# w_down by seven products of halves, with the sums of f made in the up stage

**Trace summary.** The page is one execution under the profiler, slowest core; times in us unless marked ns, Lnnn a source line. Parts: engine busy times, 40 slices in busy tenths (PEclk is TensorE's granted clock), DMA queues, the critical chain, the costliest instruction groups (busy, mean ns, idle before and its releaser), DMA issues.

```text
span 1849.0 us, 23075 instructions
## 1 busy us (share of the span) xinstructions
PE 1783.6 (96%) x8596; PEld 1484.4 (80%) x8596; DVE 906.2 (49%) x1515; ACT 719.3 (39%) x1295; POOL 917.0 (50%) x718
## 2 busy tenths in 40 slices
PE   8999999999999999999989999999999999999996
PEld 6788887888888777888867888778888888788884
DVE  6213312535444475545455535655455554656447
ACT  6434434333433224545451113744444544211222
POOL 6788754211212542323323375777677766343343
PEclk9999999999999999999999999999999999999998
DMA  5434324213122569223334343223222322754432
GB/s 171 122 103 125 108 88 149 72 55 86 52 92 69 165 208 299 87 80 97 97 114 141 133 182 132 74 85 99 83 77 73 99 80 70 265 190 169 160 103 91
DMA packets 202525, 219.39 MB, mean 119 GB/s; under 512 B 22381, under 2 KB 145437, under 8 KB 202413
## 3 DMA queue, kind: packets, MB, share of 16 engines
q1 hardware_dynamic: 164350, 144.76, 25.3%
q10 hardware_dynamic: 38064, 73.15, 11.2%
HBM read 159.14 MB, written 58.74 MB: 118 GB/s over the span
## 4 chain that ended last, share of the span: by engine, by line
PE 85%; DVE 5%; POOL 3%; ACT 2%; DMA 2%; issue 2%; SPq 1%; ACTq 0%; DVEq 0%; POOLq 0%
PE psum_all L1055 24%; PE psum_all L1057 24%; PE psum_all L1056 24%; PE psum_all L1376 1%; PE psum_all L1392 1%; PE psum_all L1394 1%; PE psum_all L1393 1%; DMA ga_st<-d_sga 1%; DVE pT_lo L1576 1%; PE psum_all L1119 1%; PE psum_all L1123 1%; POOL xs L867 1%; PE psum_all L1090 1%; PE psum_all L1121 1%; PE psum_all L1364 1%
## 5 line engine op out<-in xcount | busy, mean ns | idle before, releaser
L928 POOL CAST w_hi<-w_raw 128x512 fp32r<-128x512 f32 (+4 forms) x104 | 93.1, 895 | 495.2 <-PE psum_all L1057 462.4
L930 POOL TENSOR_TENSOR w_lo<-w_raw,w_hi 128x512 fp32r<-128x512 f32 (+4 forms) x104 | 213.2, 2050 | 8.5
L1055 PE MATMUL psum_all<-xT_hi,w_hi 128*128 128x512 f32 (+1 forms) x456 | 182.3, 400 | 7.5 <-POOL w_lo L864 3.3
L1057 PE MATMUL psum_all<-xT_hi,w_lo 128*128 128x512 f32 (+1 forms) x456 | 179.1, 393 | 0.0
L1056 PE MATMUL psum_all<-xT_lo,w_hi 128*128 128x512 f32 (+1 forms) x456 | 179.1, 393 | 0.0
L1055 PE MATMUL psum_all<-t_hi,w_hi 128*128 128x512 f32 x352 | 137.3, 390 | 2.8 <-DVE psum_all L2190 2.3
L1057 PE MATMUL psum_all<-t_hi,w_lo 128*128 128x512 f32 x352 | 137.0, 389 | 0.0
L1056 PE MATMUL psum_all<-t_lo,w_hi 128*128 128x512 f32 x352 | 137.0, 389 | 0.0
L990 POOL TENSOR_TENSOR w_lo<-s_sb,w_hi 128x512 fp32r<-128x512 f32 x88 | 112.8, 1294 | 43.9 <-ACT w_hi L2777 43.9
L944 POOL TENSOR_SCALAR p_sb<-p_sb,small 128x128 f32<-128x128 f32 (+3 forms) x64 | 48.0, 751 | 171.6 <-DVE small L1954 171.5
L990 POOL TENSOR_TENSOR w_lo<-w_raw,w_hi 128x512 fp32r<-128x512 f32 x66 | 84.8, 1287 | 57.9 <-ACT w_hi L2777 57.7
(11 more groups left out here) (536 smaller groups left out, 4873.0 us busy)
## 6 DMA issues: line engine op xcount, KB each, us to landing
w_raw<-in_w_up_dram SPq DMA_DIRECT2D x44, 512.0 KB, 4.1
f_raw<-d_f SPq DMA_DIRECT2D x44, 512.0 KB, 3.5
w_raw<-in_w_in_dram SPq DMA_DIRECT2D x36, 512.0 KB, 4.7
d_f<-up_g SPq DMA_DIRECT2D x44, 256.0 KB, 3.2
w_raw<-in_w_down_dram SPq DMA_DIRECT2D x22, 512.0 KB, 4.5
w_raw<-in_w_out_dram SPq DMA_DIRECT2D x8, 1024.0 KB, 5.1
x_tok<-in_x_dram SPq DMA_DIRECT2D x8, 512.0 KB, 6.7
d_sga<-x_st ACTq DMA_DIRECT2D x16, 256.0 KB, 2.0
```

The costliest lines, as they stand in the source:

```text
L928: wc.done(nc.gpsimd.tensor_copy(w_hi[b][:, w], src[:, w]))
L930: low = nc.gpsimd.tensor_tensor(w_lo[b][:, w], src[:, w], w_hi[b][:, w].bitcast(F32), ALU.subtract)
L1055: pe.matmul(out_ap, ah, bh, start=start and i == 0, stop=False, skip_group_check=more)
L1057: last = pe.matmul(out_ap, al, bh, start=False, stop=stop and i == len(terms) - 1, skip_group_check=more)
```

**Timings so far.**

| what | before |
|---|---|
| median of 3 runs (lowest to highest) | 1853.4 us (1850.56 to 1854.05) |
| the profiled execution, its span | 1850.84 us, 1849.0 us |
| TensorE busy | 1783.6 us (96%) |
| VectorE busy | 906.2 us (49%) |
| ScalarE busy | 719.3 us (39%) |
| GpSimd busy | 917.0 us (50%) |
| granted TensorE clock, mean | 0.993 |

**Task.**

```python
h = _layernorm(DN_ALPHA * h + mixed, ln1_g[l], ln1_b[l])
u = h @ w_up[l]                       # 1024 x 5632
u = lax.conv_general_dilated(u, conv_w[l]..., padding=[(2, 0)], ...) + conv_b[l]   # causal, 3 taps
u_gate, u_val = u[..., :D_FF], u[..., D_FF:]
f = (jax.nn.silu(u_gate) * u_val) @ w_down[l]      # 2816 x 1024
h = _layernorm(DN_ALPHA * h + f, ln2_g[l], ln2_b[l])
```

**Change tried.** The product with w_down is made of seven products of halves, too: tokens, inner axis and columns are each taken as two halves, and each of the seven products has 11 steps of 4 token tiles (77 steps in all, three matmuls for each tile). The three sums of f and one difference are made on VectorE at the end of each up pair (`f_sums`); all seven operands of the pair are stored after that, and the down stage loads each of its 77 operands from DRAM. The sums of w_down are made in the down stage, three by VectorE, two by GpSimd; halves of w_down are loaded whole. Low parts of both operands of the down stage are made on VectorE, high parts on ScalarE. The residual's gain, bias and factor alpha (`h_affine`) are applied in up pairs 1 to 8, by way of DRAM. `u2_sb` takes over the buffer of `p1_sb`, and the sum S4 of w_up that of A12. PSUM tiles of finished products are added to two quarters of the result where two need them.

```diff
-        d_f = dram("d_f", [FT, P, S])
+        d_f = dram("d_f", [7, FT // 2, P, HALF])
+        d_hz = dram("d_hz", [S, D])
...
-        u2_sb = [r(f"u2_sb{u}", [P, HALF]) for u in range(2)]
+        u2_sb = p1_sb
...
+        s4_sb = [w_raw[u][:, HALF:2 * HALF] for u in range(2)]
...
+        NK = FT // 2
+        DN_STEPS = 7 * NK
+        AR, AL = 5, 6
+        wd_all = [put("wd11", (P, NK, HALF), 32, F32, A0), put("wd12", (P, NK, HALF), 0, F32, A0), put("wd21", (P, NK, HALF), 24),
+                  put("wd22_near", (P, 8, HALF), 56), put("wd22_far", (P, 3, HALF), 80)]
+        wd11, wd12, wd21 = [[w[:, m, :] for m in range(NK)] for w in wd_all[0:3]]
+        wd22 = [wd_all[3][:, m, :] if m < 8 else wd_all[4][:, m - 8, :] for m in range(NK)]
+        fa_raw = [put(f"fa_raw{i}", (P, HALF), 54 + 2 * i, F32, A0) for i in range(AR)]
+        fa = [[put(f"fa{i}{p}", (P, HALF), 4 * i + 2 * j, F32R) for j, p in enumerate("hl")] for i in range(AL)]
+        wt2 = [put("wt2_0", (P, HALF), 30, F32, A0), put("wt2_1", (P, HALF), 54), put("wt2_2", (P, HALF), 12, F32, W0), put("wt2_3", (P, HALF), 14, F32, W0)]
...
+        f_sum = [put(f"f_sum{i}", (P, HALF), 72 + 2 * i) for i in range(3)]
...
+        DN = ("A11", "S2", "A12", "S3", "S1", "A22", "S4")
+        DN_X, DN_Y = (0, 4, 3, 7), (1, 5, 2, 6)
...
+        DN0 = XPRODUCTS + PRODUCTS
+        DN_AT = {}
+
+        def dn_at(step, *what):
+
+            DN_AT.setdefault(step, []).append(what)
+
+        for m in range(NK):
+            dn_at(5 + m // 2 if m < 6 else 2 + m, "t1", m)
+        for m in range(NK):
+            dn_at(9 + m // 2 if m < 4 else 9 + m, "t2", m)
+        for t in range(4):
+            for what, step in (("A11", 17), ("S2", 27), ("A12", 38), ("S3", 49), ("S1", 60)):
+                dn_at(step + t, what, t)
+        for m in range(NK):
+            dn_at(36 + m, "t4", m)
+        DN_SUMS = [what for step in range(DN_STEPS) for what in DN_AT.get(step, ()) if what[0] in ("t1", "t2", "t4")]
+        DN_EV = ("A11", "S2", "A12", "S3", "S1", "A22", "S4")
+
+        def dn_sum(what, m):
+
+            return sm["u_sum"], 6 * (XPAIRS + PAIRS) + DN_SUMS.index((what, m)) + 1
+
+        def dn_w(g):
+
+            p, m = divmod(g, NK)
+            return (wd11[m], wt2[m % 4], wd21[m], wd12[m], wd11[m], wd21[m], wd22[m])[p][:, :]
...
-            def f_store(m, u, half):
-                sp.wait_ge(sm["f_ok"], 4 * m + 2 * u + (half if m < PAIRS - 1 else 1 - half) + 1)
-                sp.dma_start(d_f[2 * m + u, :, half * HALF:(half + 1) * HALF], up_g[u][half][:, :]).then_inc(f_out[u], 16)
-
-            def f_load(q):
-                sp.dma_start(f_raw[q % 8][:, :], d_f[q % FT]).then_inc(tile_in[q % 8], 16)
+            def f_store(m):
+                sp.wait_ge(sm["f_sums"], m + 1)
+                for what, src, landed in (("A11", up_g[0][0], f_out[0]), ("S3", up_g[0][1], f_out[0]), ("A12", up_g[1][0], f_out[1]),
+                                          ("A22", up_g[1][1], f_out[1]), ("S1", f_sum[0], s_out), ("S2", f_sum[1], s_out), ("S4", f_sum[2], s_out)):
+                    sp.dma_start(d_f[DN.index(what), m], src[:, :]).then_inc(landed, 16)
+
+            def fa_load(g):
+                if g >= AR:
+                    sp.wait_ge(sm["fs_lo"], g - AR + 1)
+                p, m = divmod(g, NK)
+                sp.dma_start(fa_raw[g % AR][:, :], d_f[p, m]).then_inc(tile_in[g % AR], 16)
+
+            def h_loads(m):
+                j0 = 2 * m - 2
+                half = j0 // TT
+                if j0 % TT == 0:
+                    sp.wait_ge(sm["h_stored"], 16 * TT)
+                    sp.wait_ge(sm["t_pool"], len(X_POOL) + QK)
+                    if j0:
+                        sp.wait_ge(h_row[0], h_row[1] + j0)
+                    for src, dst in ((ln1_g, h_g), (ln1_b, h_b)):
+                        sp.dma_start(dst[:, :], src[0].partition_broadcast(P)[:, half * HALF:(half + 1) * HALF]).then_inc(hg_in, 16)
+                for u in range(2):
+                    if j0:
+                        sp.wait_ge(hr_out[u], hr_out_from + 16 * (m - 1))
+                    t = (j0 + u) % TT
+                    sp.dma_start(hr[u][:, :], d_h[t * P:(t + 1) * P, half * HALF:(half + 1) * HALF]).then_inc(hr_in[u], 16)
+
+            def h_stores(m):
+                j0 = 2 * m - 2
+                for u in range(2):
+                    sp.wait_ge(h_row[0], h_row[1] + j0 + u + 1)
+                    t, half = (j0 + u) % TT, j0 // TT
+                    sp.dma_start(d_hz[t * P:(t + 1) * P, half * HALF:(half + 1) * HALF], hr[u][:, :]).then_inc(hr_out[u], 16)
...
+                        sp.wait_ge(sm["up_w"], XPRODUCTS + place(m, "S4", u) + 1)
                         up_load(m + 1, u, 0)
                 if m >= 1:
-                    for u in range(2):
-                        for half in range(2):
-                            f_store(m - 1, u, half)
+                    f_store(m - 1)
+                if m in H_PAIRS:
+                    h_loads(m)
                 if m + 1 < PAIRS:
                     for u in range(2):
                         sp.wait_ge(sm["up_w"], XPRODUCTS + 14 * m + 13 + u)
                         up_load(m + 1, u, 1)
-            sp.wait_ge(sm["up_w"], XPRODUCTS + PRODUCTS)
-            slot_load(down0)
-            slot_load(down0 + 1)
-            sp.wait_ge(sm["up_mm"], XPRODUCTS + PRODUCTS - 10)
-            for u in range(2):
-                sp.wait_ge(f_out[u], 32 * 4)
-            for q in range(8):
-                f_load(q)
+                if m in H_PAIRS:
+                    h_stores(m)
+            wdq = w_down[0].rearrange("(m q p) c -> q p m c", q=2, p=P)
+            sp.wait_ge(sm["up_mm"], XPRODUCTS + place(PAIRS - 1, "A12", 1) + 1)
+            sp.dma_start(wd_all[0][:, :, :], wdq[0][:, :, NEAR]).then_inc(wd11_in[0], 16)
             for u in range(2):
                 sp.wait_ge(f_out[u], 32 * (PAIRS - 1))
-            sp.wait_ge(w_split, down0 + 1)
-            slot_load(down0 + 2)
-            for i in range(FT):
-                if i >= 3:
-                    sp.wait_ge(w_split, down0 + i - 1)
-                    slot_load(down0 + i)
-                if i == 2:
+            for g in range(AR):
+                fa_load(g)
+            sp.wait_ge(sm["up_mm"], DN0)
+            sp.dma_start(wd_all[1][:, :, :], wdq[0][:, :, FAR]).then_inc(wd12_in[0], 16)
+            sp.dma_start(wd_all[3][:, :, :], wdq[1][:, 0:8, FAR]).then_inc(wd22_in[0], 16)
+            sp.dma_start(wd_all[4][:, :, :], wdq[1][:, 8:NK, FAR]).then_inc(wd22_in[0], 16)
+            for g in range(AR, DN_STEPS):
...
+            for m in range(NK):
+                pool.wait_ge(sm["up_mm"], DN0 + 2 * NK - 2 + m)
+                pool.wait_ge(*wd22_in)
+                pool.wait_ge(*dn_sum("t1", m))
+                w_sum(wd12[m], wd22[m][:, :], wd12[m][:, :], ALU.subtract)
+            for m in range(NK):
+                pool.wait_ge(*dn_sum("t4", m))
+                w_sum(wd21[m], wd21[m][:, :], wd22[m][:, :], ALU.subtract)
...
+            def down(g, t):
+                p, m = divmod(g, NK)
+                bk = (DN_Y if p % 2 else DN_X)[t]
+                if t == 0 or g < 3 or g >= DN_STEPS - AL:
+                    pe.wait_ge(sm["fs_lo"], g + 1)
+                    pe.wait_ge(wd_lo, wd_lo_from + g + 1)
+                if m == 0 and p >= 2:
+                    pe.wait_ge(sm["dn_ev"], 4 * (p - 2) + t + 1)
+                hi, lo = fa[g % AL]
+                c = slice(t * P, (t + 1) * P)
+                last = split3(psum[bk], [(hi[:, c], lo[:, c], ring(PRODUCTS + g), ring(PRODUCTS + g, True))],
+                              start=m == 0 and p in (0, 1, 4), stop=m == NK - 1, more=p in (2, 3, 5, 6))
+                if t == 3 and g < DN_STEPS - AL:
+                    last.then_inc(sm["up_mm"], 1)
...
+            for g in range(3):
+                down(g, 0)
+                down(g, 1)
+            for t in (2, 3):
+                pe.wait_ge(sm["f_ok"], 4 * PAIRS - 3 + 2 * (t - 2))
+                for g in range(3):
+                    down(g, t)
+            for g in range(3, DN_STEPS - AL):
+                if g == NK:
+                    pe.wait_ge(sm["f_ok"], 4 * PAIRS)
+                for t in range(4):
+                    down(g, t)
+            for t in range(4):
+                for g in range(DN_STEPS - AL, DN_STEPS):
+                    down(g, t)
 
...
+            def fa_low(g):
+                ve.wait_ge(sm["fs_hi"], g + 1)
+                split_lo(fa[g % AL][1][:, :], fa_raw[g % AR][:, :], fa[g % AL][0][:, :]).then_inc(sm["fs_lo"], 1)
+
+            def wd_low(g):
+                ve.wait_ge(sm["up_hi"], DN0 + g + 1)
+                split_lo(ring(PRODUCTS + g, True), dn_w(g), ring(PRODUCTS + g)).then_inc(wd_lo, 1)
+
+            def h_affine(m):
+                for u in range(2):
+                    j = 2 * m - 2 + u
+                    ve.wait_ge(hg_in, hg_from + 32 * (j // TT + 1))
```

(195 more changed lines are left out.)

146 lines of the change are left out of this document (44 added, 102 removed).

**Estimate beforehand.** The prediction took TensorE to bound both stages. From 1853.4 us it took off 26 us (down stage) and added 45 us (up stage), giving 1872 us; it forecast 1870 us, between 1842 and 1892 us.

**After the run.** Change in run time: +2.8%.

The changed kernel takes 1902.64 us (median of 4 runs, 1900.0 to 1905.84), the kernel before 1852.24 us beside it (1850.56 to 1854.05): 1.0275 times as long, with a 95% interval of 1.0256 to 1.0295. The forecast was slower, 1870 us, between 1842 and 1892 us: the right side, but 33 us short and 11 us outside the range. The profiled execution of the changed kernel has a span of 1900.9 us, against 1849.0 us before.

The account below looks back on a forecast made before the run.

Parts of the forecast that it names:

- 45 us for this loss: Up stage: ten pairs each make TensorE wait before S4, plus the residual's scaling; 45 us lost in all.
- not 26: Down stage: net gain of 26 us, from 30 us of saved matmuls less 4 us more waiting.
- TensorE bounds both stages: Up and down stage: TensorE sets the time; in the down stage matmuls take 0.226 us each.
- 132 fewer matmuls are worth 30 us: Down stage: 924 matmuls in place of 1056 save 30 us, all on the path.
- 4 us more waiting than before in the down stage: Down stage: late w_down, the sums that follow and VectorE's additions at the first eviction cost 4 us more waiting.
- 10 forecast: Start of the down stage: 2.9 MB for the first sum of w_down take 10 us at 299 GB/s.
- the gate step waits for the stores behind the four additions: Up stage: stores follow four additions, so the next pair's gate step starts late and TensorE stands 3.5 us before S4.
- 7.3 forecast: Up stage, last multiply to gate step: additions with waits 3.5 us, two stores to landing 3.8 us more.
- the scale of the residual: Up stage: four operations between sums and value convolution, with 1.8 us of room, add perhaps 1 us a pair.

**Why the prediction was wrong in size.**

The main cause of the measured outcome is the up stage: it became 55.1 us longer (491.2 after 436.1), and two waits of TensorE per pair, with the slow matmuls behind them, are all but 2.4 us of that. With the residual's scale left out and the quarters of f stored as they become ready, the kernel took 1849.6 us in place of 1902.6, and its up stage 438.5 us. The forecast had 45 us for this loss, 10 too few. The larger part of its miss is the down stage: it gained 2.4 us, not 26. The saving of 30 us there is real; new waits (21.4 us) and slow matmuls (6.1 us) ate it. A slow matmul is one that starts 0.28 to 0.6 us after the one before, in place of 0.226 us.

- The prediction said that TensorE bounds both stages and that 132 fewer matmuls are worth 30 us. Right: 0.226 us a matmul in the down stage after the change, too, and the count fell from 1056 to 924.
- It allowed 4 us more waiting than before in the down stage. This step failed by 24 us. The forecast priced the half of w_down that the first sum waits for (11.2 us to landing, 10 forecast), but neither the queue nor the order of work behind it: the next small operand of f was requested behind 5.6 MB, landed 11.8 us after its request (median of such loads 2.6), and ScalarE and VectorE had it ahead of the parts of w_down that TensorE needed. With four operands requested ahead of the large loads and the last large load cut up, this wait of TensorE fell from 10.3 to 3.8 us, the down stage became 6.6 us shorter in the trace, and the median of the kernel fell by 10.8 us. The 3.8 us that are left are VectorE's own added work: it had no idle time there.
- It said that the gate step waits for the stores behind the four additions, which costs TensorE 3.5 us a pair before S4. The mechanism was right: in the pair traced the gate step starts 6.8 us after the last multiply (7.3 forecast) and waits for a store until then; with the quarters stored early the waits before S4 fell from 17.9 to 1.7 us, and the kernel took 1879.8 us, 22.9 less. The size was masked: in the eight pairs with the scale 1.6 to 1.9 us were seen, since the other wait came first, and mostly 2.7 us with the scale left out.
- It gave the scale of the residual perhaps 1 us a pair. This step failed. The scale was priced at four ordinary operations against 1.8 us of room. Beside GpSimd three of the four took 1.67 to 1.78 us and the first 0.94, 6.1 us in all, and their delay reached TensorE by another door: the value steps on ScalarE wait for VectorE, and the copy ahead of A12 stands behind them. That made eight waits of 2.4 us; without the scale they were gone, and the kernel took 1881.8 us, 20.9 less. How much of this is GpSimd's doing is an estimate only: at the 0.75 us that operations of this kind took when they read PSUM, the four would have been 3 us shorter, more than the wait. No run held GpSimd back in the up stage.
- The forecast had no term for slow matmuls. After a wait of 2.4 us eight matmuls started 0.43 us apart. Slow matmuls added 16.7 us in the up stage and 6.1 in the down stage: 23 us, the largest missing term.

The sum closes: 19 us were forecast (45 - 26); 10.1 more in the up stage (55.1, not 45), 23.6 more in the down stage (-2.4, not -26) and -0.8 in the stretches around them make 51.9, by which the spans differ.

What stays open: with the loads reordered on top of both up edits the kernel gained 4.1 us and not 10.8, though its down stage became 9.3 us shorter. Of the rest 2.8 us are slow matmuls behind one wait at the end of the up stage, and 2.8 us lie in a stretch that varies by 5.9 us between traces of the same work. Why equal waits are followed by a low clock at one time and not at another is not known. And no way was tried to keep the scale in the kernel without its wait; the run without it leaves work out.

**What to carry to other kernels.**

Work that is "free" on a half-idle engine is priced at the place in that engine's order where it is put: ask who stands behind it, on the next engine, too. A buffer's reuse waits for the landing of a store, so store each part when it is ready and give a derived part a buffer of its own. When a stage starts with large loads, request the small operands of its first steps ahead of them; and add, for each wait of TensorE, a range for what the clock may take after it (here 0.1 to 1.8 us behind waits of 2.4 us).

**What the runs showed of the hardware.**

- A wait of 2.41 us was followed by eight matmuls 0.43 us apart, with a granted clock of 0.55 over 3.8 us (the lower of its two levels, 1.2 GHz, for most of it); one of 1.64 us by a single distance of 0.34 us. It isn't a fixed price: with the stores made early, four of eight waits of 2.42 us were followed by a granted clock of 0.57 to 0.67 over 3.8 us and four by 1.00; with the scale left out and early stores a wait of 2.45 us at the end of the up stage left the granted clock at 1.00 in the 20 us around it.
- VectorE operations of one size, with both inputs in SBUF, took 0.69 us alone, and beside GpSimd up to 1.78 us in the up pairs and 2.54 us at the end of the down stage, while operations that read PSUM stayed at 0.69 to 0.76 us in the same pair. The Trainium skill, page "SBUF — State Buffer", section "Who interferes with whom", says that a VectorE instruction with two SBUF inputs contends with a GpSimd instruction that reads SBUF. The trace agrees: 2.45 us became 0.69 us when GpSimd's work was held back.
- A 256 KB load requested behind 5.6 MB on the same queue landed after 11.8 us, not 2.6, and SyncE itself stood 5.7 us at the last of the large requests.
